# Deferring the first half's output projection into the second half's attention loop, in a hybrid decoder layer

## The chip, the cores and the metric

One Trainium2 chip, eight NeuronCores. Each core computes one of eight sequences of the batch; all run the same program, and nothing is exchanged between them. The metric is the device time of the slowest core in microseconds.

## What is computed

The layer normalises x, projects it to the inputs of two token mixers, and merges their outputs by gates. The reference, cut to what matters here:

```python
h = rms_norm(x, norm_w)
proj = h @ w_in          # a_q a_k a_v a_gate | b_q b_k b_v b_gate b_low | m_a m_b
o_a = sliding_window_attention(rope(a_q), rope(a_k), a_v, sinks) * silu(a_gate)
y_a = o_a @ w_a_proj     # 16 heads of 64, 2 KV heads, window of 128 tokens
log_a = log_sigmoid(b_low @ b_gate_up + b_gate_bias) / 16
o_b = rms_norm(gated_linear_attention(b_q, b_k, b_v, log_a)) * silu(b_gate)
y_b = o_b @ w_b_proj     # 4 heads, chunked, with a state from chunk to chunk
merged = sigmoid(m_a) * y_a + sigmoid(m_b) * y_b
x = x + merged @ w_out
return rms_norm(x, final_norm_w)
```

A sequence has 2048 tokens of width 1024; all weights together have 10.5 million values.

## The kernel before

A core's sequence is cut into 16 blocks of 128 tokens, and these into two halves of 8 (`NHALF`, `BPH`). The program is written out in order by a small recorder (`Prog.op`, line 57): every call appends one step to the list of one engine, and works out from the reads and writes of named buffers which semaphores it has to wait for. Each engine executes its list in the order in which it was written; there is no scheduler. DMAs stand in the lists too: those of SyncE (SP) for x, out and the copies of weights, those of GpSimd (POOL) for weights that are converted from float32 to bfloat16 on the way.

Each half goes through these stages (lines 872 to 1023):

- *Normalise* (only for the first half ahead of everything; the second half's is done inside the first half's B loop).
- *Stage 1* of block 0 (`a_stage1_all`): the projections of q, of k and v, of the gate and of the merge gate, the rotation of q, the transposes of q and k. In the first half parts of it stand elsewhere.
- *A loop*, the attention, 8 iterations (line 900). Iteration i computes for block i four quads of heads: `a_scores(n, qd)` (TensorE, exponential on ScalarE, mask on VectorE) and `a_pv(n, qd)` (TensorE, three steps on VectorE, product with the gate on POOL into buffer `oa`). Between these stand the projections for block i + 1 (`a_qproj`, `a_kv`, `a_gate`, `a_mproj`), and for block i - 1 the transposes of its attention output `oa` (`a_oT`, into `fTo`) and the output projection with w_a (`a_y`, which writes `ga[:, i - 1, :]`). In iteration 7 there are the first projections of the linear mixer instead (`b_qk`, `b_v`).
- *B loop*, the gated linear attention, 8 iterations (line 960), which adds its part to `ga`.
- *Gate phase* (`emit_phase2`, only behind the first half's B loop, for the second half): float32 matmuls for the cumulated log gates.
- *C stage*, the output projection (lines 1014 to 1022). For each block `c_T` loads x and transposes `ga` (copy by ScalarE, line 392), `c_P` multiplies with w_out (`wo`) into one of the two large PSUM buffers `bigA` and `bigB`, `c_tail` adds the residual (VectorE, line 792), squares with a running sum (ScalarE, 794), takes the root by Ln and Exp (ScalarE, 796 and 798), scales (VectorE, 800) and stores (SP, 803).

Weights stand in five slots of 2 MB (`WS`, `free_slots`). `wload` takes a free slot, `wfree` returns one. The first time a weight comes by POOL from float32; `flush_stores` then writes the converted slot to a scratch tensor, and in the second half it comes from there by SP. `WCH` is the number of the eight row groups that one load DMA takes: with 8 it is one DMA for each weight. A user waits for all of its slot.

All matmul groups of 16 (two halves of 512 columns, eight row groups) are recorded at line 376 (`tm_proj`), all transposes at line 385 (`transposes`). Both large PSUM buffers are handed out in turns (`nextbig`). `rstd_pool` (line 395) computes a power of -0.5 by one small step of VectorE (396) and one of POOL (398).

Of the kernel before, what the change touches and what calls it, by code (L numbers as in the profile page):

```python
# [15 lines left out]
D = 1024  # L16
NBLK = 16
NHALF = 2
BPH = NBLK // NHALF
WCH = 8  # L20
EPS = 1e-5
O_AQ, O_AK, O_AV, O_AG = 0, 1024, 1152, 1280
O_BQ, O_BK, O_BV, O_BG = 2304, 2816, 3328, 4352
# [87 lines left out]
def build(dbg=None):  # L111
# [31 lines left out]
    with contextlib.ExitStack() as es:  # L143
# [220 lines left out]
        def wfree(name):  # L364
            free_slots.append(W.pop(name))
# [140 lines left out]
        def a_mproj(i):  # L506
            tsel = slice(i * 128, (i + 1) * 128)
            bg, Rbg = nextbig()
            Wt, Wr = wt("ma")
            tm_proj(bg, Rbg, hT, tsel, [R_hT[i]], Wt, Wr, 0, 1024)  # L510
            P.op("scalar", lambda e: e.activation(out=TM[i % 2][:], in_=bg[:], func=AF.Tanh, scale=0.5),
                 reads=[Rbg], writes=[R_TM[i % 2]])
# [102 lines left out]
        def a_stage1_all(i, n):  # L615
            bg, Rbg = a_qproj(i)
            a_rope_q(n, bg, Rbg)
            a_kv(i, n)
            a_gate(i)
            a_mproj(i)  # L620
            a_qkT(i, n)
# [7 lines left out]
        def b_qk(i):  # L629
            tsel = slice(i * 128, (i + 1) * 128)  # L630
            bg, Rbg = nextbig()
            Wt, Wr = wt("qkb")
            tm_proj(bg, Rbg, hT, tsel, [R_hT[i]], Wt, Wr, 0, 1024)
            q_ = HS[i % 2]

            def fn(e):
                e.scalar_tensor_tensor(out=q_[:, 0:512], in0=bg[:, 0:512], scalar=128.0 ** -0.5, in1=FS[0][:, 0:512],
                                       op0=ALU.mult, op1=ALU.mult)
                return e.tensor_tensor(out=q_[:, 512:1024], in0=bg[:, 512:1024], in1=FS[0][:, 512:1024], op=ALU.mult)
            P.op("vector", fn, reads=[Rbg, R_FS[0]], writes=[R_HS[i % 2]])  # L640
# [131 lines left out]
        def p1b_back(H1, i):  # L772
            transposes(TM[1], [R_TM[1]], 8, hT, [R_hT[i]], dst_sel=slice(i * 128, (i + 1) * 128))

        def c_T(H, i):
            n = H * BPH + i
            b2 = i % 2
            xs = i % 3
            P.op("sync", lambda e: e.dma_start(out=FS[xs][:], in_=x[n * 128:(n + 1) * 128, :]),
                 writes=[R_FS[xs]], chan=f"fsx{xs}")  # L780
            transposes(ga[:, i, :], [R_ga[i]], 8, fTq[b2], [R_fTq[b2]])

        def c_P(H, i):
            b2 = i % 2
            Wt, Wr = wt("wo")
            tm_proj(bigs[b2], R_bigs[b2], fTq[b2], slice(0, 128), [R_fTq[b2]], Wt, Wr, 0, 1024)
# [85 lines left out]
        for H in range(NHALF):  # L872
            blk0 = H * BPH
            if H == 0:
                wload("q", w_in_v, O_AQ)
                load_group(WKV, R_WKV, w_in_v, O_AK, 256, "wkv")
                wload("ga", w_in_v, O_AG)
                wload("ma", w_in_v, O_MA)
                wload("wa", w_a_v, 0)
                p1_head(H, 0)  # L880
                p1_head(H, 1)
                for i in range(BPH):
                    if i + 2 < BPH:
                        p1_head(H, i + 2)
                    p1_tail(H, i)

            if H == 0:
                emit_rope_tables()
            if H == 0:
                bg0, Rbg0 = a_qproj(0)  # L890
                a_rope_q(0, bg0, Rbg0)
                a_kv(0, 0)
                a_qkT(0, 0)
                emit_phase2()
            if dbg == "p2":
                dump_and_finish(); done = True; break

            if H != 0:
                a_stage1_all(0, blk0)
            for i in range(BPH):  # L900
                n = blk0 + i
                nxt = i + 1 < BPH
                prv = i - 1 >= 0
                last = not nxt
                a_scores(n, 0)
                if H == 0 and i == 0:
                    a_gate(0)
                if nxt:
                    bg, Rbg = a_qproj(i + 1)
                    a_rope_q(n + 1, bg, Rbg)  # L910
                if last:
                    if H + 1 < NHALF:
                        p1b_load(H + 1, 0)
                    b_ebenb(0)
                    b_qk(0)
                if prv:
                    a_oT(i - 1, n - 1)
                a_pv(n, 0)
                a_scores(n, 1)
                if H == 0 and i == 0:  # L920
                    a_mproj(0)
                if nxt:
                    a_kv(i + 1, n + 1)
                if prv:
                    a_y(i - 1)
                a_pv(n, 1)
                a_scores(n, 2)
                if nxt:
                    a_qT(i + 1, n + 1)
                    a_gate(i + 1)  # L930
                    a_kT(i + 1, n + 1)
                if last:
                    b_qkT(0)
                a_pv(n, 2)
                a_scores(n, 3)
                if nxt:
                    a_mproj(i + 1)
                if last:
                    b_v(0)
                a_pv(n, 3)  # L940
                if H == 0 and i in (2, 5):
                    flush_stores()
                if i == 1:
                    wload("qkb", w_in_v, O_BQ)
                if i == BPH - 2:
                    wfree("q"); wfree("ga"); wfree("ma")
                    wload("vb", w_in_v, O_BV)
                    wload("gb", w_in_v, O_BG)
                    wload("mb", w_in_v, O_MB)
            a_oT(BPH - 1, blk0 + BPH - 1)  # L950
            b_gate(0)
            a_y(BPH - 1)
            wfree("wa")
            wload("wb", w_b_v, 0)
            if dbg == "A":
                dump_and_finish(); done = True; break

            import os
            BO = os.environ.get("B_ORDER", "")
            for i in range(BPH):  # L960
                n = blk0 + i
                nxt = i + 1 < BPH
                b_att(i)
                if nxt and "1" not in BO:
                    b_ebenb(i + 1)
                    b_qk(i + 1)
                b_o(i, n)
                if n < NBLK - 1:
                    b_inc(i, 0)
                if nxt and "2" not in BO:  # L970
                    b_v(i + 1)
                if n < NBLK - 1:
                    b_inc(i, 1)
                    b_supd(i)
                b_onorm(i)
                if H + 1 < NHALF:
                    p1b_front(H + 1, i)
                if nxt and "3" not in BO:
                    b_qkT(i + 1)
                if nxt and "4" not in BO:  # L980
                    b_gate(i + 1)
                b_yT(i)
                b_m_proj(i)
                b_m_tanh(i)
                b_y(i)
                if H + 1 < NHALF:
                    p1b_back(H + 1, i)
                if H == 0 and i == 2:
                    flush_stores()
                if nxt and "1" in BO:  # L990
                    b_ebenb(i + 1)
                    b_qk(i + 1)
                if nxt and "2" in BO:
                    b_v(i + 1)
                if nxt and "3" in BO:
                    b_qkT(i + 1)
                if nxt and "4" in BO:
                    b_gate(i + 1)
                if i == BPH - 2:
                    wfree("qkb"); wfree("vb"); wfree("gb")  # L1000
                    wload("wo", w_o_v, 0)
                    if H + 1 < NHALF:
                        wload("q", w_in_v, O_AQ)
            wfree("mb"); wfree("wb")
            if H + 1 < NHALF:
                wload("ga", w_in_v, O_AG)
            if dbg == "B":
                dump_and_finish(); done = True; break

            if H + 1 < NHALF:  # L1010
                emit_phase2()
                wload("ma", w_in_v, O_MA)
                wload("wa", w_a_v, 0)
            c_T(H, 0)
            c_T(H, 1)
            for i in range(BPH):
                c_P(H, i)
                if i + 2 < BPH:
                    c_T(H, i + 2)
                c_tail(H, i)  # L1020
                if H == 0 and i == 2:
                    flush_stores()
            wfree("wo")
            if dbg == "C":
                dump_and_finish(); done = True; break

# [49 lines left out]
```

How the kernel before makes its waits and increments, by code:

```python
                def body(e):  # L97
                    for waits, fn, sem, step in self.lists[ename]:
                        for s, v in waits:
                            e.wait_ge(s, v)
                        if fn is not None:
                            fn(e).then_inc(sem, step)
```

## Time and profile before

| what | value |
|---|---|
| time, median of 3 runs (lowest to highest) | 983.9 us (982.9 to 984.97) |
| the profiled execution's own time | 982.11 us |
| its span on the slowest core (all cores) | 980.5 us (970.9 to 980.5) |
| TensorE busy, share of the span | 818.3 us, 83% |
| VectorE / ScalarE / POOL busy | 442.0 / 377.5 / 262.6 us |
| granted TensorE clock, mean of the slowest core | 0.906 |
| DMA, moved over the span | 90.77 MB |

The profile is one execution on its slowest core, and times in it count from the span's start. A row of the timeline gives start, duration, engine, line of the kernel, operation, output and input tiles (buffer numbers left out: fs for fs3), and in brackets how long the engine stood still before it and what ended that. Matmuls are pipelined: the next one starts up to 0.2 us before the end that a row shows. Times between runs agree to within 0.2% or so; the profiled execution lies 1.8 us below the median.

### The profile page before, as it was taken

How to read it: one execution, taken by the hardware profiler on the slowest of the kernel's cores; microseconds unless marked ns; L12 is line 12 of the kernel's file. 1: busy time of each engine (PE TensorE's matmuls, PEld its weight loads, DVE VectorE, ACT ScalarE, POOL GpSimd, SP SyncE). 2: the span in 40 equal slices, each digit the busy share in tenths (PEclk: the TensorE clock that was granted, in tenths of full speed). 3: DMA queues.
4: the chain of work that ended last, by engine and by line, in shares of the span. 5: the costliest groups of instructions: out<-in, count | busy, mean ns of one | idle time of the engine just before them, and what ended most of it. 6: DMA issues, size and time to landing. Idle time of an engine off the chain costs nothing.

```text
span 980.5 us, 13824 instructions; the slowest of 8 cores (970.9 to 980.5 us)
## 1 busy us (share of the span) xinstructions
PE 818.3 (83%) x4952; PEld 419.7 (43%) x4952; DVE 442.0 (45%) x725; ACT 377.5 (38%) x588; POOL 262.6 (27%) x200
## 2 busy tenths in 40 slices
PE   0359999999849999996799967999997999999693
PEld 0225545445424444443255423445553445444251
DVE  1430067767614444445100454667765434454243
ACT  2633334444413444444232522444343343444253
POOL 4010032222303454546200001222221445455100
PEclk9985699999959999999755997999999999999797
DMA  9999304500398019005910660000024200002045
GB/s 190 239 182 205 116 1 56 139 2 1 43 161 139 25 51 358 23 23 175 253 65 22 228 212 12 1 2 1 2 87 172 87 1 1 1 1 86 22 151 171
DMA packets 23221, 90.77 MB, mean 93 GB/s; under 512 B 2785, under 2 KB 3937, under 8 KB 20594
## 3 DMA queue, kind: packets, MB, share of 16 engines
q1 hardware_dynamic: 10674, 68.36, 20.7%
q0 software_dynamic: 12480, 21.53, 15.1%
q8 instruction: 40, 0.66, 0.3%
q14 instruction: 27, 0.22, 0.1%
HBM read 82.05 MB, written 29.36 MB: 114 GB/s over the span
## 4 chain that ended last, share of the span: by engine, by line
PE 57%; DMA 13%; DVE 11%; issue 9%; ACT 6%; POOL 3%; SPq 1%; DVEq 0%; ACTq 0%; POOLq 0%
PE bigA L376 21%; PE bigB L376 17%; DMA out<-fs 4%; PE ps L840 3%; DMA ws<-w_in 3%; DMA fs<-x 3%; PE tp L385 3%; PE ps L828 3%; PE pk L849 2%; DVE p_sb L571 2%; DMA ws<-w_b 2%; DVE oa L726 2%; ACT fTo L392 1%; ACT fs L501 1%; PE tp L376 1%
## 5 line engine op out<-in xcount | busy, mean ns | idle before, releaser
L376 PE MATMUL bigA<-ws,hT 128*128 128x512 bf16 x1024 | 246.0, 396 | 13.6 <-DMA ws<-w_in 7.2
L376 PE MATMUL bigB<-ws,hT 128*128 128x512 bf16 x768 | 179.7, 388 | 5.4 <-DMA ws<-w_in 3.5
L376 PEld LDWEIGHTS bigA<-ws,hT 128*128 128x128 bf16 x1024 | 101.0, 102 | 133.4 <-issue 33.9
L468 POOL TENSOR_TENSOR hs<-fs 128x1024 bf16<-128x1024 f32 x16 | 37.6, 2347 | 283.6 <-DVE fs L466 149.6
L376 PEld LDWEIGHTS bigB<-ws,hT 128*128 128x128 bf16 x768 | 74.1, 100 | 91.9 <-issue 14.4
L571 DVE TENSOR_TENSOR p_sb<-p_sb,mask 128x512 bf16<-128x512 bf16 x120 | 88.3, 776 | 16.6 <-ACT p_sb L565 16.6
L601 POOL TENSOR_TENSOR oa<-ogt,sg 128x256 bf16<-128x256 f32 x64 | 45.6, 712 | 183.4 <-DVE ogt L598 183.4
L565 ACT ACTIVATE p_sb<-ps 128x1024 bf16<-128x1024 f32 x60 | 61.5, 1026 | 82.0 <-PE ps L549 66.6
L376 PE MATMUL bigB<-ws,fTo 128*128 128x512 bf16 x384 | 88.5, 384 | 5.3 <-DMA ws<-w_b 2.1
L385 PE MATMUL tp<-ident,hs 128*128 128x128 bf16 x320 | 28.6, 241 | 45.4 <-ACT hT L392 22.5
L376 PEld LDWEIGHTS bigB<-ws,fTo 128*128 128x128 bf16 x384 | 37.6, 99 | 50.0 <-issue 9.8
L392 ACT ACTIVATE fTq<-tp 128x1024 bf16<-128x1024 bf16 x48 | 48.9, 1018 | 19.6 <-PE tp L385 19.6
L752 POOL TENSOR_TENSOR ga<-fs,ga 128x1024 bf16<-128x1024 f32 x16 | 34.0, 2127 | 78.2 <-DVE fs L750 78.2
L392 ACT ACTIVATE fTo<-tp 128x1024 bf16<-128x1024 bf16 x32 | 32.8, 1025 | 54.9 <-PE tp L385 54.9
L661 POOL TENSOR_TENSOR sg<-fs,bnw_bc 128x1024 bf16<-128x1024 f32 x16 | 37.5, 2346 | 44.8 <-DVE fs L659 44.8
L693 ACT ACTIVATE oa<-ps 128x256 bf16<-128x256 f32 x64 | 24.6, 385 | 63.0 <-PE ps L689 57.5
L385 PEld LDWEIGHTS tp<-ident,hs 128*128 128x128 bf16 x320 | 22.4, 108 | 49.6 <-issue 47.6
L718 POOL TENSOR_TENSOR S_b<-fs,decay 128x1024 bf16<-128x1024 f32 x15 | 43.1, 2873 | 0.0
L589 PE MATMUL pk<-vaug,p_sb 128*128 128x65 bf16 x496 | 25.9, 195 | 18.2 <-DVE p_sb L571 16.0
L385 PE MATMUL tp<-ident,oa 128*128 128x128 bf16 x256 | 20.7, 227 | 22.3 <-DVE oa L726 10.2
L750 DVE SCALAR_TENSOR_TENSOR fs<-tm,bigB 128x1024 f32<-128x1024 bf16 x10 | 12.2, 1221 | 58.4 <-PE bigB L376 58.4
L849 PEld LDWEIGHTS pk<-triL,fs 128*128 128x128 f32 x128 | 31.3, 334 | 16.5 <-issue 16.5
(152 smaller groups left out, 1124.3 us busy)
## 6 DMA issues: line engine op xcount, KB each, us to landing
fs<-x SPq DMA_DIRECT2D x32, 512.0 KB, 4.8
ws<-w_in POOLq DMA_DIRECT2D x7, 2048.0 KB, 31.4
out<-fs SPq DMA_DIRECT2D x16, 512.0 KB, 4.5
ws<-w_a POOLq DMA_DIRECT2D x1, 2048.0 KB, 93.1
wscr_q<-ws SPq DMA_DIRECT2D x1, 2048.0 KB, 15.2
wscr_ga<-ws SPq DMA_DIRECT2D x1, 2048.0 KB, 13.9
wscr_ma<-ws SPq DMA_DIRECT2D x1, 2048.0 KB, 14.3
wscr_wa<-ws SPq DMA_DIRECT2D x1, 2048.0 KB, 6.3
```

Of the source, the lines that this page charges most:

```text
L376: last = e.matmul(ps_tile[:, j0:j0 + w_], lhsT=lhs[:, c, lhs_sel], rhs=Wt[:, c, wcol0 + j0:wcol0 + j0 + w_], start=(c == 0), stop=(c == 7))
L385: last = e.transpose(out=tp5[:, chunk0 + k, :], in_=src[:, k * 128:(k + 1) * 128], identity=ident[:])
L392: P.op("scalar", lambda e: e.activation(out=o_, in_=tp5[:, chunk0:chunk0 + nchunks, :], func=AF.Copy), reads=[R_tp5], writes=list(dst_res))
L468: P.op("gpsimd", lambda e: e.tensor_tensor(out=HS[0][:], in0=FS[0][:], in1=FS[1][:], op=ALU.add), reads=[R_FS[0], R_FS[1]], writes=[R_HS[0]])
L565: P.op("scalar", lambda e: e.activation(out=p_sb[u][:], in_=S5, func=AF.Exp, scale=0.125), reads=[R_ps6, R_ps7], writes=[R_psb[u]])
L571: last = e.tensor_tensor(out=p_sb[u][:, par, :, :, :], in0=p_sb[u][:, par, :, :, :], in1=mask2[:].unsqueeze(2).to_broadcast([128, 2, 2, 12 ...
L601: P.op("gpsimd", lambda e: e.tensor_tensor(out=OA[sl][:, qd * 256:(qd + 1) * 256], in0=OGT[:, u, :], in1=SG[sl][:, qd * 256:(qd + 1) * 256 ...
L661: P.op("gpsimd", lambda e: e.tensor_tensor(out=SG[i % 2][:].rearrange("p (h v) -> p h v", h=4), in0=FS[0][:].rearrange("p (h v) -> p h v", ...
L718: return e.tensor_tensor(out=S_b[:], in0=FS[2][:].rearrange("p (h v) -> p h v", h=4), in1=dcb, op=ALU.mult)
L752: P.op("gpsimd", lambda e: e.tensor_tensor(out=ga[:, i, :], in0=FS[1][:], in1=ga[:, i, :], op=ALU.add), reads=[R_FS[1], R_ga[i]], writes=[ ...
L828: P.op("tensor", lambda e: e.matmul(pg[:, 0:512], lhsT=blT[0:17, i * 128:(i + 1) * 128], rhs=gup_sb[0:17, :], start=True, stop=True), read ...
L849: last = e.matmul(pk4[:, cc:cc + 2], lhsT=fl[:, h * 128:(h + 1) * 128], rhs=triL[:, 126:128], start=True, stop=True)
```

## The change

The C stage of the first half is taken out of its place behind the gate phase. Its eight blocks go into the second half's A loop: a new `cf_block(0, i)` stands in iteration i behind `a_scores(n, 3)` and `a_mproj(i + 1)`, and ahead of `a_pv(n, 3)`; iteration 6 has blocks 6 and 7. `ga[:, i, :]` is read there before `a_y` of the second half writes it, one iteration later. A block uses one buffer for x and the result, `fs3`, one for the transposed input, `hs1`, and takes the root by `rstd_pool` in place of Ln and Exp. The C stage of the second half stays as it is.

`wo` thus holds its slot up to iteration 6 of that loop, and the second half's `qkb`, which was loaded in iteration 1, is loaded into it there. `b_qk(0)` of the second half moves in iteration 7 from ahead of `a_oT` to behind `a_scores(n, 1)`. The copy of `wo` to the scratch tensor is written ahead of the loads of `ma` and `wa`. And `WCH` is 4: every weight load is issued as two halves.

```diff
-WCH = 8
+WCH = 4
...
+        def cf_load(Hc, i):
+            n = Hc * BPH + i
+            P.op("sync", lambda e: e.dma_start(out=FS[3][:], in_=x[n * 128:(n + 1) * 128, :]),
+                 writes=[R_FS[3]], chan="fsx3")
+
+        def cf_block(Hc, i):
+            n = Hc * BPH + i
+            transposes(ga[:, i, :], [R_ga[i]], 8, mT_v, [R_HS[1]])
+            bg, Rbg = nextbig()
+            Wt, Wr = wt("wo")
+            tm_proj(bg, Rbg, mT_v, slice(0, 128), [R_HS[1]], Wt, Wr, 0, 1024)
+            P.op("vector", lambda e: e.scalar_tensor_tensor(out=FS[3][:], in0=bg[:], scalar=0.25, in1=FS[3][:], op0=ALU.mult, op1=ALU.add),
+                 reads=[Rbg, R_FS[3]], writes=[R_FS[3]])
+            P.op("scalar", lambda e: e.activation(out=HS[2][:], in_=FS[3][:], func=AF.Square, accum_out=small[:, 54:55]),
+                 reads=[R_FS[3]], writes=[R_HS[2], R_cf[0]])
+            rstd_pool(small[:, 54:55], 1, 1.0 / D, small[:, 55:56], small[:, 56:57], R_cf[0], R_cf[1], R_cf[2])
+            P.op("vector", lambda e: e.scalar_tensor_tensor(out=FS[3][:], in0=FS[3][:], scalar=small[:, 56:57], in1=fnw_bc[:, 0, :],
+                                                            op0=ALU.mult, op1=ALU.mult),
+                 reads=[R_FS[3], R_cf[2], res("fnw")], writes=[R_FS[3]])
+            P.op("sync", lambda e: e.dma_start(out=out[n * 128:(n + 1) * 128, :], in_=FS[3][:]),
+                 reads=[R_FS[3]], writes=[R_FS[3]], chan="fsx3")
...
             if H != 0:
+                cf_load(H - 1, 0)
                 a_stage1_all(0, blk0)
...
-                    b_qk(0)
+                    if H == 0:
+                        b_qk(0)
...
                 a_scores(n, 1)
+                if last and H > 0:
+                    b_qk(0)
...
                 if nxt:
                     a_mproj(i + 1)
+                if H > 0 and i <= BPH - 2:
+                    cf_block(H - 1, i)
+                    if i == BPH - 2:
+                        cf_load(H - 1, BPH - 1)
+                        cf_block(H - 1, BPH - 1)
+                    else:
+                        cf_load(H - 1, i + 1)
...
                 a_pv(n, 3)
...
-                if i == 1:
+                if i == 1 and H == 0:
                     wload("qkb", w_in_v, O_BQ)
                 if i == BPH - 2:
+                    if H > 0:
+                        wfree("wo")
+                        wload("qkb", w_in_v, O_BQ)
                     wfree("q"); wfree("ga"); wfree("ma")
...
                 emit_phase2()
+                flush_stores()
                 wload("ma", w_in_v, O_MA)
                 wload("wa", w_a_v, 0)
...
+            if H + 1 == NHALF:
...
```

The order on VectorE, in an iteration of the second half's A loop, from the mask of the fourth quad of heads (L571) over pv(3) (L593 to L598) to the rotation of the next q (L460). Before:

```order
L571 TENSOR_TENSOR p_sb<-p_sb,mask 128x512 x2
L593 TENSOR_TENSOR small<-pk,sinkexp 128x4
L595 RECIPROCAL small<-small 128x4
L598 TENSOR_TENSOR ogt<-pk,small 128x256
L571 TENSOR_TENSOR p_sb<-p_sb,mask 128x512 x2
L460 TENSOR_TENSOR fs<-bigA,cos_t 128x1024
```

The same place on VectorE in the change (its lines 789, 396 and 794 are the residual, the scaling of the sum of squares and the final multiply of the deferred block):

```order
L571 TENSOR_TENSOR p_sb<-p_sb,mask 128x512 x2
L789 SCALAR_TENSOR_TENSOR fs<-bigB,fs 128x1024
L396 TENSOR_SCALAR small<-small 128x1
L794 SCALAR_TENSOR_TENSOR fs<-fs,small,fnw_bc 128x1024
L593 TENSOR_TENSOR small<-pk,sinkexp 128x4
L595 RECIPROCAL small<-small 128x4
L598 TENSOR_TENSOR ogt<-pk,small 128x256
L571 TENSOR_TENSOR p_sb<-p_sb,mask 128x512 x2
```

The three steps of the deferred block stand ahead of pv(3)'s.

On TensorE, from the merge gate's matmuls in iteration 6 of the second half's A loop into iteration 7, in the change (tp<-ident,ga are the transposes of a deferred block, bigA<-ws,hs and bigB<-ws,hs its matmuls, tp<-ident,oa the transposes of the attention output, bigA<-ws,hT at the end `b_qk(0)`):

```order
L376 MATMUL bigB<-ws,hT 128x512 x16
L385 MATMUL tp<-ident,ga 128x128 x8
L376 MATMUL bigA<-ws,hs 128x512 x16
L385 MATMUL tp<-ident,ga 128x128 x8
L376 MATMUL bigB<-ws,hs 128x512 x16
L589 MATMUL pk<-vaug,p_sb 128x65 x8
L549 MATMUL ps<-fTq,kT_2 128x128 x4
L549 MATMUL ps<-fTq,kT_0 128x128 x4
L385 MATMUL tp<-ident,oa 128x128 x8
L589 MATMUL pk<-vaug,p_sb 128x65 x8
L549 MATMUL ps<-fTq,kT_2 128x128 x4
L549 MATMUL ps<-fTq,kT_0 128x128 x4
L376 MATMUL bigA<-ws,hT 128x512 x16
```

Two blocks stand one behind the other here, and `b_qk(0)` comes behind the second scores; before, it stood ahead of the transposes of `oa`.

On SP, the end of the second half's A loop and the loads for its B loop in the change (L780 is x of a deferred block, L797 its store):

```order
L780 DMA fs<-x 128x1024
L797 DMA out<-fs 128x1024
L347 DMA ws<-wscr_qkb 128x4096 x2
L347 DMA ws<-wscr_vb 128x4096 x2
L347 DMA ws<-wscr_gb 128x4096 x2
L347 DMA ws<-wscr_mb 128x4096 x2
```

The load of qkb stands behind the last deferred block's store and directly ahead of the three others.

## Rows read from the trace of the kernel before

**Rows 1.** Windows: start and end, length, busy us and instructions by engine, clock, DMA.

```profile
530.30:571.40 41.10, 33.95 (x194) 17.04 (x195) 16.01 (x13) 18.03 (x34) 0.00 (x0) 0.93 0.51 179
638.60:719.00 80.40, 75.10 (x621) 40.05 (x617) 58.58 (x125) 32.98 (x37) 20.67 (x20) 1.00 0.01 1
```

**Rows 2.** Timeline of TensorE, from the C stage to the second half's first scores.

```profile
533.38 5.10 PE L376 MATMUL bigA<-ws,fTq 128*128 128x512 bf16 x16
...
585.20 6.45 PE L376 MATMUL bigA<-ws,hT 128*128 128x512 bf16 x16 [4.05 <-DVE fs L466]
...
594.74 0.61 PE L549 MATMUL ps<-fTq,kT 64*128 64x128 bf16 x8 [0.62 <-ACT kT L525]
595.28 4.86 PE L376 MATMUL bigB<-ws,hT 128*128 128x512 bf16 x16
```

**Rows 3.** Timeline of all engines in the second half's A loop.

```profile
662.92 1.02 ACT L392 ACTIVATE fTo<-tp 128x1024 bf16<-128x1024 bf16 x1 [2.98 <-PE tp L385]
...
664.09 1.03 PE L376 MATMUL tp<-wkv,hT 128*128 128x256 bf16 x8 [0.75 <-ACT fTo L392]
...
674.00 3.63 PE L376 MATMUL bigB<-ws,hT 128*128 128x512 bf16 x16
...
677.78 1.02 ACT L511 ACTIVATE tm<-bigB 128x1024 bf16<-128x1024 f32 x1 [2.02 <-PE bigB L376]
...
678.64 0.16 DVE L593 TENSOR_TENSOR small<-pk,sinkexp 128x4 f32<-128x4 f32 x1 [0.65 <-PE pk L589]
...
679.89 0.67 POOL L601 TENSOR_TENSOR oa<-ogt,sg 128x256 bf16<-128x256 f32 x1 [2.18 <-DVE ogt L598]
...
682.26 0.61 PE L385 MATMUL tp<-ident,oa 128*128 128x128 bf16 x8
```

**Rows 4.** Timeline: power step in the B loop, and tail of a C block.

```profile
381.55 0.14 DVE L396 TENSOR_SCALAR small<-small 128x1 f32<-128x1 f32 x1
...
383.34 0.55 POOL L398 TENSOR_TENSOR small<-small,neghalf 128x1 f32<-128x1 f32 x1
384.00 1.28 DVE L766 SCALAR_TENSOR_TENSOR tm<-fs,small,normw_bc 128x1024 bf16<-128x1024 f32 x1 [2.32 <-POOL small L398]
...
543.14 1.22 DVE L792 SCALAR_TENSOR_TENSOR fs<-bigB,fs 128x1024 f32<-128x1024 f32 x1
...
545.41 0.19 ACT L794 ACTIVATION_READ_ACCUMULATOR oa<-fs 128x1 f32 x1
```

**Rows 5.** Chain that ended last: a store of the C stage, start, us.

```profile
580.79 2.88 DMA out<-fs
```

**Rows 6.** DMA issues: KB each, median us to landing; last, line 779's loads of x.

```profile
ws<-wscr_q SPq DMA_DIRECT2D x1, 2048.0 KB, 10.9
...
ws<-w_o POOLq DMA_DIRECT2D x1, 2048.0 KB, 34.5
...
ws<-wscr_qkb SPq DMA_DIRECT2D x1, 2048.0 KB, 9.6
...
ws<-wscr_wo SPq DMA_DIRECT2D x1, 2048.0 KB, 7.7
...
DMA to landing us min/median/max: 3.5/4.7/16.8
```

**Rows 7.** Line 333 on POOL: issue ns min/median/max, first and last start.

```profile
L333 POOL DMA_DIRECT2D ws<-w_o x1: 974/974/974, 458.4 to 458.4; - x1
```

**Rows 8.** Timeline of TensorE at the end of the second half's A loop.

```profile
734.30 3.63 PE L376 MATMUL bigB<-ws,hT 128*128 128x512 bf16 x16
...
744.79 3.61 PE L376 MATMUL bigB<-ws,fTo 128*128 128x512 bf16 x16 [0.69 <-ACT fTo L392]
...
767.40 0.39 PE L672 MATMUL pk<-fTq 128*128 128x128 bf16 x4
```

**Rows 9.** A wait in the first half's B loop: timeline row, then a window behind it.

```profile
320.09 5.30 PE L376 MATMUL bigB<-ws,fTo 128*128 128x512 bf16 x16 [2.06 <-DMA ws<-w_b]
322.00:324.00 2.00, 2.00 (x7) 0.63 (x5) 0.00 (x0) 0.00 (x0) 0.00 (x0) 0.50 0.00 0
```

More of the change, by code:

```diff
@@ L773, in p1b_back @@
             transposes(TM[1], [R_TM[1]], 8, hT, [R_hT[i]], dst_sel=slice(i * 128, (i + 1) * 128))
+        R_cf = [Res("cf0"), Res("cf1"), Res("cf2")]
+        mT_v = HS[1][:].rearrange("p (c t) -> p c t", t=128)
+        def cf_load(Hc, i):
[18 more added lines that the diff above has]
+                 reads=[R_FS[3]], writes=[R_FS[3]], chan="fsx3")
         def c_T(H, i):
@@ L1011, in build @@
                 emit_phase2()
+                flush_stores()
                 wload("ma", w_in_v, O_MA)
                 wload("wa", w_a_v, 0)
[L1014 to L1023, printed above, removed]
+            if H + 1 == NHALF:
+                c_T(H, 0)
+                c_T(H, 1)
+                for i in range(BPH):
+                    c_P(H, i)
+                    if i + 2 < BPH:
+                        c_T(H, i + 2)
+                    c_tail(H, i)
+                wfree("wo")
             if dbg == "C":
```

## Prediction

> **What bounds the kernel now.** I read the windows by stage first, then TensorE's timeline across the change of halves, then one iteration of the attention loop on all engines, then the transfers. The windows [rows 1] show the two stages that matter. The first half's output projection runs from 530.3 to 571.4 with TensorE busy 33.95 of 41.1 us. Four iterations of the second half's attention loop take 80.4 us with TensorE busy 75.1, at a granted clock of 1.00: one iteration is 20.1 us, and TensorE has 1.3 us of it free. So the loop that is to receive the projection is bound by TensorE already; it has no room to hide matmuls, only short waits to fill. What the change can win is what the projection stage costs beyond its own matmuls, and the start behind it: the second half's first matmuls stand behind the projection's tails, 4.05 us ahead of 585.20 alone, and run slowly then (6.45 us for 16 matmuls that take 3.63 in the loop) [rows 2, 3].
>
> **The start of the second half.** In the kernel before, TensorE reaches the first scores of the second half at 594.74 [rows 2]. After the change the projection of q follows the gate phase at 530.3. Its 16 matmuls take 5.10 us there (those of row 533.38 have nearly the same position), the k and v projection 1.03 [rows 3], gate and merge gate 3.63 each, and from the end of the last one to the scores it is 594.74 less 591.65, 3.1. The scores start at 530.3 + 5.1 + 1.0 + 7.3 + 3.1 = 546.8: 47.9 us earlier. The next 16 matmuls (595.28) take 4.86 where the loop's take 3.63; with the dense start I count on the latter, 1.2 more. Won: 49.1 us. The weights must be there for it. SP now stores wo before it loads ma and wa, and waits for wo's load: 458.4 + 34.5 = 493 [rows 6, 7]. The merge gate needs ma at 540; three transfers of 10.9 us one behind the other end at 526. I cost that at nothing.
>
> **One deferred block in the loop.** Let T be the end of the merge gate's matmuls, 674.00 + 3.63 = 677.63. Before, the transposes of the attention output of the block before start at 682.26, T + 4.6 [rows 3]; what follows them (k and v, y, the exponentials) hangs on them and is not changed. Now the deferred block is between. Its transposes run at T, but their copy stands on ScalarE behind the merge gate's tanh, which ends at T + 1.2; the copy takes 1.02 and its handover to TensorE 0.15 (662.92 to 664.09): matmuls from T + 2.3 to T + 5.9. VectorE then adds the residual, 0.1 to start and 1.22: T + 7.2. Square and its read-out end 1.24 later (543.14 + 1.22 to 545.41 + 0.19): T + 8.5 [rows 4]. VectorE's scaling, 0.14, and POOL's power, 0.55, with handovers of 0.1 to 0.2: T + 9.5. The last VectorE step, 1.28 and 0.1: T + 10.9.
>
> The wait that counts is here. VectorE works in the order of its list, and pv(3) of the same iteration stands behind that last step. While VectorE waits for ScalarE and POOL, it does not touch pv(3). From pv(3)'s first VectorE step to the end of POOL's product it is 678.64 to 680.56, 1.9 us, and the transposes follow 0.1 later: T + 12.9. TensorE has pv(3), scores(0) and the projection of the next q meanwhile, 4.1 us, and is done at T + 10.0: it stands 2.9 us. So a block costs 12.9 - 4.6 = **8.3 us**, where its own transposes and matmuls are 4.1. The edges: 5.4 if pv(3) came ahead of the tail (TensorE alone, T + 10.0), 8.9 if each of six handovers takes 0.1 more. I take 8.3, which the order on VectorE gives. Six iterations (blocks 0 to 5): 49.8 us. With that the 49.1 are spent before block 6 begins.
>
> **Clock.** The loop now has two waits per iteration, 1.8 us ahead of the deferred matmuls and 2.9 ahead of the transposes. Today's wait of 0.75 leaves the clock at 1.00 [rows 1, 3]; a wait of 2.06 us, up to 320.09, was followed by a granted clock of 0.50 (the lower level, 1.2 GHz) from 322 to 324, and 16 matmuls took 5.30, 1.7 more [rows 9]. Between 0 and 2 x 1.7 per iteration I take 1.2, since part of a slow stretch falls into a wait: 7 us for six.
>
> **Two blocks in the last but one iteration.** Blocks 6 and 7 go one behind the other through one buffer, fs3. Block 6 ends on VectorE at T + 10.9. Its store must land before x of block 7 is loaded, 2.9 us [rows 5]; the load takes 3.5 to 4.7 [rows 6]. VectorE stands at the residual of block 7 till T + 17.4 to 18.6, and its chain of 4.9 us ends at T + 22.9, about. pv(3) is behind it, the transposes start at T + 25. TensorE has the second block's matmuls in this time and little else, and stands over 10 us. Then qkb: its slot is wo's now, and SP has the store of block 7 ahead of its load. It goes out at T + 23.4 and takes 9.6 us (7.7 for the last load of wo, 10.9 for q) [rows 6]: T + 33. The q/k projection of the linear mixer, moved one step back for this, waits for it, 6 to 7 us. After so much idle time its 16 matmuls take up to 6.45 (row 585.20): T + 39.5. From y of block 6 to the first linear attention it stays 744.79 to 767.40, 22.6 [rows 8]: T + 62. Before, T is 734.30 + 3.63 = 737.93 and the linear attention starts at 767.40, T + 29.5. This costs **32.5 us**; 27 with the shortest load and full clock, 35 with the longer ones. vb, gb and mb follow qkb in the same queue, and their first uses stand 8 us apart or more, as much as one of these loads takes: nothing.
>
> **Halves of weight loads.** Each load is issued as two. An issue takes POOL 0.97 us [rows 7], beside a transfer of 34.5; as both halves are awaited, nothing starts sooner. I cost it at nothing, between -1 and +2 us over the program (up to two more issues on the path of a load that is awaited, or one of them landing earlier). Square, copy and VectorE's steps of the deferred blocks are those of the removed stage, and what they cost in the loop is in the 8.3.
>
> **Sum.** -49.1 + 49.8 + 7 + 32.5 = +40 us to the profiled execution's 982.1, which is 1.8 under the median of the runs: 1022 there, **1024** as a median.
>
> **Rivals.**
>
> *The loop hides the tails (faster).* If VectorE's chain came out from under TensorE's work, a block would cost its 4.1 us of TensorE: 8 x 4.1 = 33 against 49, 968 as a median, and 976 if qkb's load is still waited for. It decides at one comparison: from the residual to the transposes, T + 5.9 to T + 12.9, against 4.1 us of other work on TensorE. 7.0 is well over 4.1, so the chain shows. For it speaks that VectorE is busy only 58.6 of 80.4 us [rows 1]; but in strict order that time can't be used. The Trainium skill gives the reasoning for such a change (Perfetto Trace Analysis, Optimization Strategy): where the most contended engine changes from stage to stage, interleaving the stages may gain. The trace does not meet that condition here, TensorE is the busiest in both stages; by the rule the time would be this rival's. Chance 0.04.
>
> *Only the chain is hidden.* A block costs 5.4 and the end is as above: -49.1 + 32.4 + 32.5 = +16, 1000. It needs pv(3) ahead of the tail, against the order on VectorE. Chance 0.05, slower all the same.
>
> *The clock falls at every wait.* Both waits of an iteration are followed by a slow stretch, 3.4 us, and the end takes its upper 35: -49.1 + 49.8 + 20.4 + 35 = +56, 1040. The 2.06 us row speaks for it; that the new waits stand between dense matmuls, against. Chance 0.10.
>
> *The stage moves, but the start does not.* If ma came late, part of the 49 us would not be had. It would have to land after 540, 47 us behind wo, and no load from the copies in rows 6 takes a quarter of that. Chance under 0.01, counted with the one before.
>
> **Numbers.** The forecast has 0.81. The range takes its bounds (a block 7.5 to 8.9, clock 0 to 3.4 per iteration, end 27 to 35) and reaches both slower rivals: 1004 to 1042. About 0.2% is what a measurement of this kernel can tell from no change. Faster by more than that 0.04, within it 0.01 (between the first two rivals), slower 0.95.
>
> **What would show it.** First scores of the second half near 547. An iteration of 28 to 30 us in place of 20.1, with VectorE waiting for POOL's power ahead of the final multiply and TensorE some 3 us for POOL's product of the attention output. In the last but one iteration VectorE waiting for x, then TensorE for qkb's load. The first linear attention near 807, not 767, and the rest unchanged. Wrong, if iterations take under 26 us, or if the first scores start after 555.

## The result and the profile after

The changed kernel takes 1030.77 us (median of 8 runs, 1028.62 to 1033.55), the kernel before 983.59 (8 runs, 981.74 to 984.97): a ratio of 1.048, 95% interval 1.0464 to 1.0495. It is 47 us slower. The forecast was 1024 with a range of 1004 to 1042. Some runs, of the kernel before and of one experiment, came out some per cent longer, with the cores of one die at a lower granted clock; all times, ranges and ratios leave those out.

The profiled execution took 1031.92 us, 49.8 more than the one of before. From its page, span and busy times:

```profile
span 1030.2 us, 13823 instructions; the slowest of 8 cores (1018.2 to 1030.2 us)
...
PE 830.2 (81%) x4952; PEld 426.3 (41%) x4952; DVE 445.3 (43%) x733; ACT 371.9 (36%) x572; POOL 273.6 (27%) x219
```

The work is nearly the same as before; TensorE is 11.9 us busier, which is clock and no work, and the remaining 38 us of the 49.7 by which the span grew are TensorE standing idle. The windows of the slowest core (core 3) say where; columns as in [rows 1], the clock is the third number from the end:

```profile
528.90:568.40 39.50, 32.21 (x193) 15.88 (x194) 18.60 (x37) 11.03 (x13) 6.77 (x5) 0.84 0.00 1
568.40:752.00 183.60, 151.72 (x1071) 79.03 (x1069) 105.09 (x205) 60.60 (x72) 34.32 (x37) 0.90 0.10 35
752.00:817.20 65.20, 35.99 (x226) 17.79 (x224) 17.18 (x34) 15.25 (x18) 5.18 (x9) 0.79 0.45 153
```

The first is the start of the second half, from the gate phase's end to T of iteration 0 (T as in the prediction: the end of the merge gate's 16 matmuls); the second is six iterations with a deferred block each; the third goes from T of iteration 6, the iteration with two blocks, to the first linear attention. Before, T of iteration 0 is the end of this row, 617.8:

```profile
614.19 3.63 PE L376 MATMUL bigB<-ws,hT 128*128 128x512 bf16 x16
```

Against before:

| stretch | before, us | after, us | difference | forecast |
|---|---|---|---|---|
| up to the end of the gate phase | 530.3 | 528.9 | -1.4 | 0 |
| gate phase's end to T of iteration 0 | 87.5 | 39.5 | -48.0 | -49.1 |
| T of iteration 0 to T of iteration 6 | 120.1 | 183.6 | +63.5 | +56.8 |
| T of iteration 6 to the first linear attention | 29.5 | 65.15 | +35.7 | +32.5 |
| from there to the end | 213.1 | 213.0 | 0 | 0 |

The differences add up to 49.7, all of what the span grew by (each trace on its slowest core). TensorE's timeline at the start:

```profile
528.89 4.95 PE L376 MATMUL bigA<-ws,hT 128*128 128x512 bf16 x16
...
544.75 0.40 PE L549 MATMUL ps<-fTq,kT 64*128 64x128 bf16 x8 [0.62 <-ACT kT L525]
545.09 5.31 PE L376 MATMUL bigB<-ws,hT 128*128 128x512 bf16 x16
```

The first scores stand at 544.75 where they stood at 594.74 [rows 2], and no load is waited for. The 16 matmuls behind them are slow again, 5.31 (4.86 before). One iteration of the loop on TensorE (a block's transposes, its matmuls, the next q, the transposes of the attention output, k and v, y):

```profile
564.75 3.63 PE L376 MATMUL bigB<-ws,hT 128*128 128x512 bf16 x16
568.21 0.61 PE L385 MATMUL tp<-ident,ga 128*128 128x128 bf16 x8
570.77 3.61 PE L376 MATMUL bigA<-ws,hs 128*128 128x512 bf16 x16 [1.95 <-ACT hs L392]
...
574.89 3.63 PE L376 MATMUL bigB<-ws,hT 128*128 128x512 bf16 x16
581.28 0.61 PE L385 MATMUL tp<-ident,oa 128*128 128x128 bf16 x8 [2.77 <-POOL oa L601]
...
583.16 1.86 PE L376 MATMUL tp<-wkv,hT 128*128 128x256 bf16 x8 [0.69 <-ACT fTo L392]
584.82 4.32 PE L376 MATMUL bigA<-ws,fTo 128*128 128x512 bf16 x16
```

T is 568.38; the transposes of `oa` start at T + 12.9, as forecast, 2.77 us after TensorE had nothing else left. Behind this wait k and v take 1.86 instead of 1.03 and y 4.32 instead of 3.6: the clock is down, the granted clock from 583.2 to 585.0 is 0.50. The view of waits, for TensorE from 568 to 752, says that TensorE waits there in all six iterations (total, times, longest):

```profile
PE tp L385 <- POOL oa L601: 17.2, 6, 3.2
```

Why POOL is late stands on VectorE, ScalarE and POOL, here in the iteration around 700:

```profile
697.91 1.22 DVE L789 SCALAR_TENSOR_TENSOR fs<-bigA,fs 128x1024 f32<-128x1024 f32 x1 [8.03 <-PE pk L589]
699.28 1.06 ACT L791 ACTIVATE hs<-fs 128x1024 bf16<-128x1024 f32 x1 [7.39 <-DVE fs L789]
...
700.53 0.15 DVE L396 TENSOR_SCALAR small<-small 128x1 f32<-128x1 f32 x1 [1.40 <-ACT hs L791]
700.83 0.55 POOL L398 TENSOR_TENSOR small<-small,neghalf 128x1 f32<-128x1 f32 x1 [11.23 <-DVE small L396]
701.49 1.28 DVE L794 SCALAR_TENSOR_TENSOR fs<-fs,small,fnw_bc 128x1024 f32<-128x1024 f32 x1 [0.81 <-POOL small L398]
702.69 0.15 DVE L593 TENSOR_TENSOR small<-pk,sinkexp 128x4 f32<-128x4 f32 x1
...
703.86 0.67 POOL L601 TENSOR_TENSOR oa<-ogt,sg 128x256 bf16<-128x256 f32 x1 [2.49 <-DVE ogt L598]
```

pv(3)'s own matmuls end at 697.6 on TensorE. Its first VectorE step (L593) starts at 702.69, 5 us later: it stands in the list behind a residual, a wait of 1.40 for ScalarE's square, a wait of 0.81 for POOL's power and a multiply of 1.28. In this iteration the block's own matmuls are slow too (5.24 us); in the first one, where they are not, the same distance is 4.7 us (574.62 to 579.30). The Trainium skill states that the queues of ScalarE, VectorE and GpSimd are strictly first in, first out (PSUM — Partial Sum Buffer, Engine vs sequencer instructions); the trace agrees, by these 5 us in which a ready step does not run, 2.2 of them with VectorE standing still.

The iteration with two blocks, on SP, VectorE and TensorE:

```profile
748.38 3.63 PE L376 MATMUL bigB<-ws,hT 128*128 128x512 bf16 x16
...
763.44 0.34 SPq L797 DMA_DIRECT2D out<-fs  x1
...
766.50 0.33 SPq L780 DMA_DIRECT2D fs<-x  x1
770.18 1.22 DVE L789 SCALAR_TENSOR_TENSOR fs<-bigB,fs 128x1024 f32<-128x1024 f32 x1 [6.81 <-DMA fs<-x]
...
775.78 1.04 SPq L347 DMA_DIRECT2D ws<-wscr_qkb  x2
...
777.06 1.01 PE L385 MATMUL tp<-ident,oa 128*128 128x128 bf16 x8 [11.15 <-POOL oa L601]
...
787.17 5.51 PE L376 MATMUL bigA<-ws,hT 128*128 128x512 bf16 x16 [8.12 <-DMA ws<-wscr_qkb]
...
817.16 0.39 PE L672 MATMUL pk<-fTq 128*128 128x128 bf16 x4
```

T is 752.01. Block 6's store goes out at 763.44, x of block 7 3.06 later when the store has landed, and VectorE stands 6.81 us for it. TensorE stands 11.15 for the attention output behind that, then 8.12 for qkb.

### The profile page after: what moved, and what is told of

The parts are those of the page before. It is cut to its first block, busy times and chain, and to the rows that moved or that the text cites. A ratio compares the mean times of both kernels' runs of the same rounds, so it can differ in the third digit from the quotient of the medians.

```text
span 1030.2 us, 13823 instructions; the slowest of 8 cores (1018.2 to 1030.2 us)
## 1 busy us (share of the span) xinstructions
PE 830.2 (81%) x4952; PEld 426.3 (41%) x4952; DVE 445.3 (43%) x733; ACT 371.9 (36%) x572; POOL 273.6 (27%) x219
## 4 chain that ended last, share of the span: by engine, by line
PE 57%; DMA 11%; DVE 11%; issue 10%; ACT 6%; POOL 4%; SPq 0%; DVEq 0%; ACTq 0%; POOLq 0%
PE bigA L376 21%; PE bigB L376 18%; PE ps L865 3%; DMA ws<-w_in 3%; DMA fs<-x 3%; PE tp L385 3%; PE ps L853 3%; PE pk L874 2%; DMA out<-fs 2%; PE tp L376 2%; DMA ws<-w_b 2%; DVE oa L726 1%; ACT fTo L392 1%; POOL S_f L717 1%; DMA fnw_bc<-fnorm_w 1%
## 5 line engine op out<-in xcount | busy, mean ns | idle before, releaser
L376 PE MATMUL bigA<-ws,hT 128*128 128x512 bf16 x976 | 236.7, 399 | 15.1 <-DMA ws<-wscr_qkb 8.1
L376 PE MATMUL bigB<-ws,hT 128*128 128x512 bf16 x816 | 190.8, 388 | 3.1 <-DMA ws<-w_in 2.9
L376 PEld LDWEIGHTS bigA<-ws,hT 128*128 128x128 bf16 x976 | 97.1, 102 | 130.4 <-issue 36.6
L376 PEld LDWEIGHTS bigB<-ws,hT 128*128 128x128 bf16 x816 | 78.9, 100 | 94.3 <-issue 11.8
L571 DVE TENSOR_TENSOR p_sb<-p_sb,mask 128x512 bf16<-128x512 bf16 x120 | 91.4, 802 | 10.3 <-ACT p_sb L565 10.3
L376 PE MATMUL bigB<-ws,fTo 128*128 128x512 bf16 x336 | 78.5, 388 | 4.8 <-DMA ws<-w_b 2.2
L398 POOL TENSOR_TENSOR small<-small,neghalf 128x4 f32<-128x4 f32 (+1 forms) x32 | 25.1, 783 | 136.3 <-DVE small L396 136.3
L392 ACT ACTIVATE fTo<-tp 128x1024 bf16<-128x1024 bf16 x32 | 32.8, 1024 | 64.8 <-PE tp L385 64.8
L376 PEld LDWEIGHTS bigB<-ws,fTo 128*128 128x128 bf16 x336 | 33.4, 100 | 45.6 <-issue 10.1
L376 PE MATMUL bigA<-ws,fTo 128*128 128x512 bf16 x176 | 43.8, 406 | 1.9 <-DVE fs L659 1.9
L392 ACT ACTIVATE fTq<-tp 128x1024 bf16<-128x1024 bf16 x40 | 40.7, 1017 | 11.7 <-PE tp L385 11.7
L385 PEld LDWEIGHTS tp<-ident,hs 128*128 128x128 bf16 x320 | 22.4, 108 | 51.8 <-issue 49.8
L385 PEld LDWEIGHTS tp<-ident,oa 128*128 128x128 bf16 x256 | 17.8, 107 | 62.5 <-issue 60.8
```

Source lines behind the costliest of these rows:

```text
L376: last = e.matmul(ps_tile[:, j0:j0 + w_], lhsT=lhs[:, c, lhs_sel], rhs=Wt[:, c, wcol0 + j0:wcol0 + j0 + w_], start=(c == 0), stop=(c == 7))
L385: last = e.transpose(out=tp5[:, chunk0 + k, :], in_=src[:, k * 128:(k + 1) * 128], identity=ident[:])
L392: P.op("scalar", lambda e: e.activation(out=o_, in_=tp5[:, chunk0:chunk0 + nchunks, :], func=AF.Copy), reads=[R_tp5], writes=list(dst_res))
L571: last = e.tensor_tensor(out=p_sb[u][:, par, :, :, :], in0=p_sb[u][:, par, :, :, :], in1=mask2[:].unsqueeze(2).to_broadcast([128, 2, 2, 12 ...
```

## The experiments

The theory: the loss has three parts that can be taken away singly, VectorE's order (its list makes pv(3) wait for the block's tail), the clock behind the wait that this causes, and the double block with qkb behind it. The rivals: the loss is the matmuls themselves in a loop that has no room for them, whatever the order; or it is the loads (halves, queue). Each run was made beside runs of the kernel before; ratios are to those. Beside the first four runs below the kernel before took 984.73, 1.1 more than beside the changed kernel. Of each edit the lines that matter are shown; `...` stands for others.

**The tail of a block one iteration later.** For blocks 0 to 5, scaling, power, final multiply and store are taken out of `cf_block` into a function of their own, which is called in the next iteration; the load of the next x, which has to follow the store, moves with them.

```diff
...
                 a_scores(n, 2)
+                if H > 0 and 1 <= i <= BPH - 2:
+                    cf_fin(H - 1, i - 1)
+                    cf_load(H - 1, i)
...
```

> Blocks 0 to 5 are finished (scaling of the sum, power, final multiply, store) one iteration later, behind the third scores; transposes, matmuls, residual and square stay where the change has them; blocks 6 and 7 stay whole. Theory (VectorE's order: pv(3) stands behind the tail): the wait of 2.8 us ahead of the transposes of the attention output goes in six iterations, 17 us, and the slow clock behind it too, about 2 us each, 12 more: 1001 to 1014 us. Rival (the loop is longer because TensorE has more work and waits for the copy of the transposed input): within 5 us of 1030.8.

Measured: 1003.81 us (1002.31 to 1006.03), ratio 1.0198 (1.017 to 1.0226). A window over the six iterations and one of them on TensorE (where a group of 16 matmuls has x15, one record is missing):

```profile
571.50:725.40 153.90, 136.00 (x1055) 72.80 (x1072) 100.58 (x205) 60.64 (x72) 34.30 (x37) 1.00 0.11 39
```

```profile
644.89 3.63 PE L376 MATMUL bigA<-ws,hT 128*128 128x512 bf16 x16
...
650.86 3.61 PE L376 MATMUL bigB<-ws,hs 128*128 128x512 bf16 x15 [1.90 <-ACT hs L392]
...
658.44 0.61 PE L385 MATMUL tp<-ident,oa 128*128 128x128 bf16 x8
...
660.37 1.03 PE L376 MATMUL tp<-wkv,hT 128*128 128x256 bf16 x8 [0.54 <-ACT fTo L392]
...
670.41 3.63 PE L376 MATMUL bigB<-ws,hT 128*128 128x512 bf16 x16
```

The same VectorE work, in another order: the wait at `oa` is gone, k and v take 1.03 again, the clock of the window is 1.00 where it was 0.90, and an iteration takes 670.41 less 644.89, 25.5 us. That is 20.1 and the 5.4 that the prediction gave as the edge "TensorE alone". The 27 us won are from the loop (153.9 between the same points in place of 183.6). So the order, with the clock behind the wait that it causes, costs 29.7 of the 63.5 us by which the loop grew; the rest is the block's own transposes and matmuls and the wait of 1.9 ahead of them.

**Eight matmuls more in the wait.** Ahead of the transposes of `oa` TensorE gets eight matmuls of 512 columns whose result nothing reads. This adds work and leaves every wait of VectorE as it is.

```diff
...
+                if H > 0 and prv and nxt:
+                    cf_dummy(i)
                 if prv:
                     a_oT(i - 1, n - 1)
```

> Eight matmuls of 512 columns whose result is overwritten are added ahead of the transposes of the attention output in iterations 1 to 6, where TensorE waits 2.8 us: 1.7 us of work in a wait. Theory on the clock (the waits let it fall, and the k and v projection and y behind them run slowly, some 2 us an iteration): the clock stays up and the time falls by 6 to 13 us, to 1018 to 1025. Rival (the extra time per iteration is in VectorE's chain alone): within 2 us of 1030.8, or above.

Measured: 1022.68 us (1020.6 to 1025.39), ratio 1.0388 (1.0359 to 1.0417). The window over the same six iterations, then TensorE in one of them:

```profile
574.00:746.90 172.90, 149.86 (x1119) 77.93 (x1118) 104.82 (x205) 60.54 (x72) 34.48 (x37) 0.98 0.11 37
```

```profile
640.36 1.89 PE L789 MATMUL tp<-ws,hT 128*128 128x512 bf16 x8
643.35 0.61 PE L385 MATMUL tp<-ident,oa 128*128 128x128 bf16 x8 [1.10 <-POOL oa L601]
...
645.27 1.03 PE L376 MATMUL tp<-wkv,hT 128*128 128x256 bf16 x8 [0.75 <-ACT fTo L392]
```

The transposes still start 13.1 us behind the block's first ones, but what follows runs at full clock, and the iteration takes 28.15 us (a block's transposes at 602.13, 630.27, 658.42). 28.15 less 20.1 is 8.05: the block by itself, forecast at 8.3. What the mean iteration of the changed kernel has beyond that, 30.6 less 28.15, is the clock: 2.4 us, twice the 1.2 that I took. On this core, the slowest, the clock still fell in two iterations (k and v 1.45 at 673.42, a block's matmuls 5.24 at 691.04), so 10.7 of 14.7 us (183.6 less 6 x 28.15) were had back in this trace, and 8.1 in the median. On four of the eight cores it never fell there, and the six iterations took 169.5.

**The transposes ahead of the merge gate.** Only a block's transposes move, so that their copy is done before the matmuls need it.

```diff
...
                 a_scores(n, 3)
+                if H > 0 and i <= BPH - 2:
+                    cf_T(i)
                 if nxt:
                     a_mproj(i + 1)
```

> Only the transposes of a deferred block move, to ahead of the merge gate's matmuls (block 7's stay). Theory: the wait of 1.9 us ahead of the deferred matmuls goes in seven iterations, and as the chain on VectorE starts by as much earlier, the time falls by all of it: 11 to 14 us, to 1017 to 1020. The wait for the attention output stays at 2.8 us and the clock still falls there. Rival (the waits trade places: one shrinks, the other grows): within 4 us of 1030.8.

Measured: 1019.94 us (1019.68 to 1022.5), ratio 1.0366 (1.034 to 1.0393), in the expected stretch. A block's matmuls and the transposes of `oa` behind them:

```profile
571.88 3.62 PE L376 MATMUL bigA<-ws,hs 128*128 128x512 bf16 x16
...
582.40 1.01 PE L385 MATMUL tp<-ident,oa 128*128 128x128 bf16 x8 [2.77 <-POOL oa L601]
```

Iterations take 27.9 to 29.5 us in place of 29.2 to 33.3. The 1.9 us ahead of the matmuls are gone, the 2.8 at `oa` stay, and the clock falls behind them as before. A wait that one takes away ahead of another wait is won here, as the whole chain moves up by it; the transposes wait 0.9 for another copy in their new place (`kT`), and the gain is net of that.

**qkb into another slot.** The last use of q in the loop is the projection in iteration 6; qkb is loaded into its slot behind that, ahead of block 7's transfers.

```diff
...
+                if H > 0 and i == BPH - 2:
+                    wfree("q")
+                    wload("qkb", w_in_v, O_BQ)
...
```

> qkb is loaded into q's slot, right behind the last projection of q, ahead of both last blocks' stores on the queue; all else as in the change. Theory: the wait of 8.1 us for qkb in the last iteration goes, to 1021 to 1023; the wait of 11 us for the attention output of block 6 stays. Rival: vb, now first behind the stores, is what is late next, and gives back 3 us or more: 1026 or above.

Measured: 1025.15 us (1024.2 to 1029.73), ratio 1.0421 (1.039 to 1.0451): 2 us above what was expected. In the trace the wait for qkb is gone, and vb, which is next, is not waited for either:

```profile
783.59 4.36 PE L376 MATMUL bigA<-ws,hT 128*128 128x512 bf16 x15 [0.34 <-ACT fTo L392]
```

From block 7's transposes to the first linear attention it is 48.4 us in the median of the eight cores, where the changed kernel has 56.1: 7.7 won, as thought. But the loop ahead of it took 1.7 us more in the mean of the cores and began 1.2 later. In that profile the gain is whole where it arises, and part of it is lost to what comes ahead. Most of the longer loop is the clock: behind the wait of 2.18 ahead of the fifth deferred block the matmuls took 5.2 on seven of the eight cores, on two in the profile of the changed kernel. Those cores take 188.5 to 189.8 us from block 0's transposes to block 7's, the others of both profiles 185.5 to 187.4. With whole loads (next) it is all eight cores, so this comes without any new place for qkb; what decides it is open.

**Whole loads.** `WCH` is 8 again, as before the change.

```diff
-WCH = 4
+WCH = 8
```

> The change with whole weight loads again (WCH 8). Theory: the halves cost nothing that is waited for: within 2 us of 1030.8. Rival (twice the issues, or the halves' order in the queue, are part of the loss): 1027 or below.

Measured: 1030.87 us (1030.27 to 1032.15), ratio 1.0497 (1.0471 to 1.0523); with halves 1030.77 (ratio 1.048). The halves make no difference that these runs can tell.

**One block in each of eight iterations.** The parts put together, with the two deferred blocks of iteration 6 pulled apart: transposes of a block ahead of the merge gate in the iteration before, matmuls, residual and square behind scores(0), where q's projection follows them on TensorE, the tail behind scores(2), qkb in q's slot, its projection `b_qk(0)` back in its old place. What the program computes is the same.

```diff
...
+                if H > 0:
+                    cf_P(H - 1, i)
                 if nxt:
                     bg, Rbg = a_qproj(i + 1)
...
                 a_scores(n, 2)
+                if H > 0:
+                    cf_fin(H - 1, i)
+                    if nxt:
+                        cf_load(H - 1, i + 1)
...
                 a_scores(n, 3)
+                if H > 0 and nxt:
+                    cf_T(i + 1)
                 if nxt:
                     a_mproj(i + 1)
...
```

> All of it together: one block in each of eight iterations; its transposes ahead of the merge gate's matmuls of the iteration before, its matmuls behind the first scores, its tail from the scaling on behind the third scores; qkb into q's slot behind the last projection of q, mb into wo's slot at the end. Theory: the start's 48 us are won, a block costs its 4.1 us of TensorE, 33 in all, and nothing waits at the end: 966 to 974 us, below the kernel before. Rival (a loop bound by TensorE gives back what the start wins, by waits and the clock): 983 or above.

Measured: **969.6 us** (968.83 to 970.38), ratio 0.9869 (0.9849 to 0.9889). It beats both kernels. TensorE, from one `oa` to the next:

```profile
633.46 0.61 PE L385 MATMUL tp<-ident,oa 128*128 128x128 bf16 x8
...
635.39 1.03 PE L376 MATMUL tp<-wkv,hT 128*128 128x256 bf16 x8 [0.75 <-ACT fTo L392]
...
657.76 0.61 PE L385 MATMUL tp<-ident,oa 128*128 128x128 bf16 x8
```

24.3 us, 20.1 and 4.2: the block's own transposes and matmuls, which the prediction counts at 4.1, and nothing else. Time and price are those of its rival "the loop hides the tails" (968), with an order that the change does not have.

**The same with the tail back in its place.** One thing is undone in that version: scaling, power and multiply stand directly behind the square again, and the store and the load of the next x move up with them.

```diff
                 if H > 0:
                     cf_P(H - 1, i)
+                    cf_fin(H - 1, i)
+                    if nxt:
+                        cf_load(H - 1, i + 1)
...
                 a_scores(n, 2)
-                if H > 0:
-                    cf_fin(H - 1, i)
-                    if nxt:
-                        cf_load(H - 1, i + 1)
```

> The version with one block per iteration, with one thing put back: scaling, power and final multiply stand directly behind the square in VectorE's list again, not behind scores(2). In the trace of that version the residual ends at 655.86, VectorE then stands 2.16 us for the projection of q, its rope starts at 658.03, and TensorE needs VectorE's next result only in pv(0)'s normalisation some 4 us later. Theory (a wait on VectorE costs what of it is not covered by TensorE's other work until the next thing that it needs of VectorE): square, power and multiply then end about 3.4 us behind the residual, at 659.3, so the rope starts 1.3 later and TensorE waits 0 to 1.3 more per iteration: 969.6 plus 0 to 10, so 970 to 980, with an iteration of 24.3 to 25.6. Rival (any wait of VectorE for POOL ahead of the loop's own steps costs its length and a fall of the clock, wherever it stands): 2.9 us or more in each of 8 iterations, 993 or more, iterations of 27 or more.

Measured: 979.23 us (8 runs, 977.92 to 980.58), ratio 0.995 (0.993 to 0.997). VectorE and TensorE in one iteration:

```profile
637.44 0.15 DVE L396 TENSOR_SCALAR small<-small 128x1 f32<-128x1 f32 x1 [1.40 <-ACT hs L792]
...
638.40 1.28 DVE L798 SCALAR_TENSOR_TENSOR fs<-fs,small,fnw_bc 128x1024 f32<-128x1024 f32 x1 [0.81 <-POOL small L398]
...
639.60 1.22 DVE L460 TENSOR_TENSOR fs<-bigA,cos_t 128x1024 f32<-128x1024 f32 x1
...
645.80 0.40 PE L589 MATMUL pk<-vaug,p_sb 128*128 128x65 bf16 x8 [1.46 <-DVE p_sb L571]
```

VectorE waits for the same two things as in the changed kernel, 1.40 and 0.81. But here TensorE has q's projection meanwhile, and VectorE itself stood for that anyway. Of the 3.6 us from the residual's end to the multiply's end, only 1.46 reach TensorE; the iteration is 25.7 us, 1.4 more, and the clock stays up. The rival's 993 is out: a wait in VectorE's list costs what TensorE has no other work for.

## Why the prediction was right, and where it was short

*The start* came as forecast: scores 15.9 us behind the gate phase where 16.5 were worked out, no load late. The 1.2 us that I counted on for the next 16 matmuls were not had; they took 5.31, so that 48.0 were won and not 49.1.

*One block.* The chain held to a tenth: matmuls at T + 2.4 (T + 2.3), `oa` at T + 12.9, TensorE waiting 2.8 to 3.2 us (2.9). With the clock up a block costs 8.05 (8.3), as the run with the eight matmuls shows, and with pv(3) free of the tail 5.4, as the run with the tail moved shows. So the reason given, VectorE's order, is shown, not only argued.

*The clock* is the step that was mis-sized: "Between 0 and 2 x 1.7 per iteration I take 1.2". It measured 2.4 on the slowest core, 14.7 us for six where I had 7 (2.1 in the median of the eight cores, whose six iterations take 181.3). I discounted the row of 1.7 [rows 9] since part of a slow stretch might fall into a wait. Little of it does: behind the wait at `oa` come k and v and y, 24 matmuls one behind the other. k and v lose 0.83 each time, y 0.3 to 2.1 (3.88 to 5.73 in place of 3.62), together 11.6 us over six iterations, and one block's own matmuls 1.6 more (5.24 at 692.14). This made 7.7 of the 9.7 us by which the span's growth (49.7) is over the sum of 40; the end made 3.2, and the blocks, shorter than forecast, gave 1.5 back.

*The double block.* x of block 7 at the residual at T + 18.2 (17.4 to 18.6), `oa` at T + 25.05 (T + 25), qkb at T + 35.2 (T + 33), first linear attention at T + 65.15 (T + 62). On the median of the eight cores the last is T + 61.9; the slowest core lost 3 more in two sets of 16 matmuls behind that (5.31 at 800.38 and 4.86 at 809.02, against 3.63 and 3.62 on core 5). Wait for qkb: 8.12 (6 to 7); 7.7 of it could be taken away.

*The halves* at nothing: confirmed. *The rivals:* "only the chain is hidden" (1000) is what the kernel does once the tail is moved: 1003.8. "The clock falls at every wait" (1040) is half true: in every iteration at one of the two waits, and only once (692.14) at both. The Trainium skill (Perfetto Trace Analysis, Optimization Strategy) proposes interleaving where the most contended engine changes in time. Its condition is not met here, TensorE is the busiest in both stages, and the change as it was made lost 4.8%; yet interleaving in another order won 1.3%. What could be won was not another engine's free time but TensorE's waits in the removed stage and in the start behind it.

## What to carry to other kernels

Before a chain over several engines is moved into a loop, look at what stands behind each of its waits on every engine's list: the chain costs what the bound engine has no other work for, and where a few small steps stand in one engine's list can decide more than half of what a move costs (27 us of a 47 us loss here). Cut the chain at its waits and put each piece where its input is already there and where the bound engine has a long piece of its own in front of it. And spread the pieces evenly; two in one iteration, through one buffer and ahead of a load that is needed next, cost as much here as three or four single ones.

## What was not expected of the hardware

Added work shortened the kernel. Eight matmuls of no use, 1.89 us, in a wait of 2.8 to 3.2 took the median from 1030.77 to 1022.68: with them the granted clock over the loop is 0.98, without them 0.90. And what a wait does to the clock differs more than its length suggests: behind the waits of 2.8 to 3.2 at `oa` k and v took 1.86 in all six iterations (1.45 to 1.87 on the other cores), where 1.03 is full speed, while behind six waits of 1.90 to 2.18 ahead of a block's matmuls, in the version with the tail moved, the clock stayed at 1.00. In the changed kernel one of 2.18 at the same place was followed by 5.24, on this core and one other, and by 3.61 on the other six. Waits of 3.31 were followed by both: 16 matmuls took 3.61 on core 3 of the changed kernel and 5.30 in the version with the tail moved. And a wait of 0.75, which follows one of 1.10, had slow matmuls behind it in one iteration of the run with the eight matmuls, and none in the iterations around it. The rows, two of the changed kernel, one with the tail moved, two with the eight matmuls:

```profile
692.14 5.24 PE L376 MATMUL bigA<-ws,hs 128*128 128x512 bf16 x16 [2.18 <-ACT hs L392]
...
761.72 3.61 PE L376 MATMUL bigB<-ws,hs 128*128 128x512 bf16 x16 [3.31 <-ACT hs L392]
```

```profile
735.08 5.30 PE L376 MATMUL bigB<-ws,hs 128*128 128x512 bf16 x16 [3.31 <-ACT hs L392]
```

```profile
673.42 1.45 PE L376 MATMUL tp<-wkv,hT 128*128 128x256 bf16 x8 [0.75 <-ACT fTo L392]
674.66 4.93 PE L376 MATMUL bigB<-ws,fTo 128*128 128x512 bf16 x16
```

What decides between the two was not tried.
